# Two transformer blocks in float32 on one core: score pairs in one bank, the key transpose in its own bank, and reciprocals written broadcast

### What is the reference?

```python
def first_block(...):                      # 8 query heads, 2 key heads of 64; window 128
    att = sliding_window_attention(aq, ak, av, sinks)
    ret = retention_chunkwise(rq, rk, rv)  # 4 heads, keys 128, values 256, chunks of 128
    ret = head_group_norm(ret, gain) * silu(rg)
    merged = sigmoid(ga) * (att @ w_att_o) + sigmoid(gr) * (ret @ w_ret_o)
    x = x + merged @ w_out
    ...
# retention, one chunk of one head:
scores = (qi @ ki.T) * decay_intra
o = scores @ vi + (qi @ state) * decay_q
state = decay_chunk * state + (ki * decay_k).T @ vi
# window attention: query head h uses key head h // 4; a sink joins each softmax
scores = qb @ kb.T - slope * dist;  probs = softmax([scores, sink])[..., :-1];  out = probs @ vb
# second block: dilated attention of 8 heads, written as one softmax with biases
out = (exp(s - max) / sum) @ v
```

### Which lines change?

In the first attention, a pair was heads j and j+4 (the two key heads, on rows 0 to 63 and 64 to 127); it is now two neighbouring heads of one key head g, both on the same 64 rows, and their scores go to the two halves of one bank, which is freed once. The output projection's weights lose the matching permutation. The retention's key transpose gets a bank of its own ("rt"), which ScalarE frees with RKN; VectorE frees the scores' bank with STM, and ScalarE no longer waits for STM. On VectorE STM comes ahead of ON. In the second attention, VectorE's reciprocal writes ARB itself, with each sum read 64 times; ScalarE's copy (spread) is gone, and the reciprocal of u+1 comes behind scaled(u). The lines that only follow the new indices are cut.

```diff
         return slice(t * 128, t * 128 + 128)
 
-    A1 = [(t, j) for t in range(NT) for j in range(4)]
+    A1 = [(t, g, jp) for t in range(NT) for g in range(2) for jp in range(2)]
     R1 = [(t, h) for t in range(NT) for h in range(4)]
...
             b = open_bank(("rs", s))
             w.wait_ge(*qk_in(h, t))
-            e.matmul(PS[:, b, 0:128], qk(2 * h + 1, t), qk(2 * h, t), start=True, stop=True)
-            e.transpose(PS[:, b, 128:256], qk(2 * h + 1, t), ID[:, :]).then_inc(*bk.fill(("rs", s)))
+            e.matmul(PS[:, b, 0:128], qk(2 * h + 1, t), qk(2 * h, t),
+                     start=True, stop=True).then_inc(*bk.fill(("rs", s)))
+            b = open_bank(("rt", s))
+            e.transpose(PS[:, b, 0:128], qk(2 * h + 1, t), ID[:, :]).then_inc(*bk.fill(("rt", s)))
 
...
             if t < NT - 1:
                 b = open_bank(("rst", q))
+                w.wait_ge(*bk.out(("rt", q)))
                 e.matmul(PS[:, b, 0:256], RKN[:, q % 2, :], v, start=True, stop=True).then_inc(*bk.fill(("rst", q)))
...
 
         def att_scores(s):
-            t, j = A1[s]
+            t, g, jp = A1[s]
             lo = 128 if t == 0 else 0
+            rows = slice(64 * g, 64 * g + 64)
+            b = open_bank(("as", s))
             w.wait_ge(*c.at("xr0", "ak"))
             w.wait_ge(*queries_in(t))
-            b2 = [open_bank(("as", s, e2)) for e2 in range(2)]
             for e2 in range(2):
-                rows = slice(64 * e2, 64 * e2 + 64)
-                e.matmul(PS[:, b2[e2], lo:256], queries(j, t)[rows, :], AK[rows, (t - 1) * 128 + lo:(t + 1) * 128],
-                         start=True, stop=True).then_inc(*bk.fill(("as", s, e2)))
+                mm = e.matmul(PS[:, b, e2 * 256 + lo:e2 * 256 + 256], queries(2 * jp + e2, t)[rows, :],
+                              AK[rows, (t - 1) * 128 + lo:(t + 1) * 128], start=True, stop=True)
+            mm.then_inc(*bk.fill(("as", s)))
 
         def att_values(q):
-            t, j = A1[q]
+            t, g, jp = A1[q]
             b = open_bank(("apv", q))
             w.wait_ge(*bk.out(("at", q)))
             w.wait_ge(*c.at("xr1", "av"))
             for e2 in range(2):
                 k0 = 1 if t == 0 else 0
                 for kb in range(k0, 2):
-                    mm = e.matmul(PS[64 * e2:64 * e2 + 64, b, 0:128], AV[:, t - 1 + kb, 64 * e2:64 * e2 + 64],
+                    mm = e.matmul(PS[64 * e2:64 * e2 + 64, b, 0:128], AV[:, t - 1 + kb, 64 * g:64 * g + 64],
                                   PT[q % 2][:, blk(2 * e2 + kb)], start=(kb == k0), stop=(kb == 1))
...
             r, hc, key = i // 2, slice(h * 64, h * 64 + 64), ("pv", u)
             b = open_bank(key)
-            w.wait_ge(*c.at("c_ra", u))
+            w.wait_ge(*c.at("c_r", u))
             for e2 in range(2):
...
             if s < nr:
                 t, h = R1[s]
-                key = "rs", s
+                key = "rt", s
                 w.wait_ge(*bk.full(key))
-                w.wait_ge(*c.at("r_st", s))
                 if s >= 2:
                     w.wait_ge(*bk.full(("rst", s - 2) if R1[s - 2][0] < NT - 1 else ("ro", s - 2)))
-                e.activation(RKN[:, s % 2, :], PS[:, bk.at(key), 128:256], ACT.Copy,
+                e.activation(RKN[:, s % 2, :], PS[:, bk.at(key), 0:128], ACT.Copy,
                              scale=DECK[:, h:h + 1]).then_inc(*bk.free(key))
...
                              scale=AR[:, m:m + 1]).then_inc(*c.inc("a_sc0", q))
             if 0 <= a < n1:
-                t, j = A1[a]
-                lo, p, m = 128 if t == 0 else 0, a % 3, 2 * (a % 4)
+                t, g, jp = A1[a]
+                lo, p, m, h0 = 128 if t == 0 else 0, a % 3, 2 * (a % 4), 4 * g + 2 * jp
+                w.wait_ge(*bk.out(("as", a)))
                 for e2 in range(2):
-                    w.wait_ge(*bk.out(("as", a, e2)))
                     e.activation(PB[:, p, e2, lo:256], PB[:, p, e2, lo:256], ACT.Exp, scale=-1.0,
                                  bias=AM[:, m + e2:m + e2 + 1], accum_out=AS[:, m + e2:m + e2 + 1])
                 for e2 in range(2):
                     ex = e.activation(AE[:, m + e2:m + e2 + 1], AM[:, m + e2:m + e2 + 1], ACT.Exp,
-                                      bias=SINK[:, j + 4 * e2:j + 4 * e2 + 1])
+                                      bias=SINK[:, h0 + e2:h0 + e2 + 1])
                 ex.then_inc(*c.inc("a_e", a))
...
                          ACT.Copy).then_inc(*c.inc("c_rb", u))
 
-        def spread(u):
-            w.wait_ge(*c.at("c_r", u))
-            if u:
-                w.wait_ge(*bk.full(("pv", u - 1)))
-            r = AR[:, 2 * u % 8:2 * u % 8 + 2]
-            e.activation(ARB[:, :, :], bass.AP(r.tensor, r.offset, [r.ap[0], [1, 2], [0, 64]]), ACT.Copy).then_inc(
-                *c.inc("c_ra", u))
-
         def att_places(t, u):
...
                 exponentials(s)
                 beside(s)
-            if 0 <= u + 1 < N_EV:
-                spread(u + 1)
             if u >= 0:
...
 
             a = s - LAG_A
+            if s < nr:
+                h = R1[s][1]
+                key = "rs", s
+                w.wait_ge(*bk.full(key))
+                if s >= 2:
+                    w.wait_ge(*bk.full(("ro", s - 2)))
+                w.wait_ge(*c.at("decays", "all"))
+                e.tensor_tensor(STM[:, s % 2, :], PS[:, bk.at(key), 0:128], DECT[:, h, :],
+                                ALU.mult).then_inc(*bk.free(key))
             q = s - 2
...
                 e.tensor_scalar(ON[:, o, :], PS[:, bk.at(("ro", q)), 0:256], RS[:, sb + 6:sb + 7],
                                 RS[:, sb + 9:sb + 10], ALU.subtract, ALU.mult).then_inc(*bk.free(("ro", q)))
-            if s < nr:
-                h = R1[s][1]
-                key = "rs", s
-                w.wait_ge(*bk.full(key))
-                if s >= 2:
-                    w.wait_ge(*bk.full(("ro", s - 2)))
-                w.wait_ge(*c.at("decays", "all"))
-                e.tensor_tensor(STM[:, s % 2, :], PS[:, bk.at(key), 0:128], DECT[:, h, :],
-                                ALU.mult).then_inc(*c.inc("r_st", s))
             q = a - 1
...
                 e.reciprocal(AR[:, m:m + 2], AD[:, m:m + 2]).then_inc(*c.inc("a_r", q))
             if 0 <= a < n1:
-                t, j = A1[a]
-                lo, p, m = 128 if t == 0 else 0, a % 3, 2 * (a % 4)
+                t, g, jp = A1[a]
+                lo, p, m, h0 = 128 if t == 0 else 0, a % 3, 2 * (a % 4), 4 * g + 2 * jp
+                key = "as", a
+                w.wait_ge(*bk.full(key))
                 if a >= 3:
                     w.wait_ge(*bk.full(("at", a - 3)))
                 else:
                     w.wait_ge(*c.at(f"h{LAST_DONE[p]}_1", (0, NB0 - 1)))
                 for e2 in range(2):
-                    h, key = j + 4 * e2, ("as", a, e2)
-                    w.wait_ge(*bk.full(key))
-                    e.tensor_tensor_reduce(
-                        PB[:, p, e2, lo:256], PS[:, bk.at(key), lo:256], AB[:, h, lo:256],
-                        1.0, NSINK[:, h:h + 1], ALU.add, ALU.min, AM[:, m + e2:m + e2 + 1]).then_inc(*bk.free(key))
+                    h = h0 + e2
+                    mx = e.tensor_tensor_reduce(
+                        PB[:, p, e2, lo:256], PS[:, bk.at(key), e2 * 256 + lo:e2 * 256 + 256], AB[:, h, lo:256],
+                        1.0, NSINK[:, h:h + 1], ALU.add, ALU.min, AM[:, m + e2:m + e2 + 1])
+                mx.then_inc(*bk.free(key))
             q = s - 1
...
         def reciprocals(u):
             w.wait_ge(*c.at("c_e", 2 * u + 1))
-            m = 2 * u % 8
-            e.reciprocal(AR[:, m:m + 2], AS[:, m:m + 2]).then_inc(*c.inc("c_r", u))
+            sums = AS[:, 2 * u % 8:2 * u % 8 + 2]
+            e.reciprocal(ARB[:, :, :], bass.AP(sums.tensor, sums.offset, [sums.ap[0], [1, 2], [0, 64]])).then_inc(
+                *c.inc("c_r", u))
 
...
                 w.wait_ge(*bk.full(V_LAST))
                 e.memset(VR[1][64:128, :], 0.0).then_inc(*c.inc("c_z", 1))
-            if s % 2 == 0 and 0 <= u + 1 < N_EV:
-                reciprocals(u + 1)
+            if s == LAG_V - 1:
+                reciprocals(0)
             if u == N_EV - 1 and s % 2 == 0:
                 w.wait_ge(*bk.full(("t2", n2 - 1)))
                 for j in range(3):
                     gating_lo(j)
             if u >= 0 and s % 2 == 0:
                 scaled(u)
+                if u + 1 < N_EV:
+                    reciprocals(u + 1)
         n_split[0] = max(n_split[0], OPU[U["u_out2", 7]] + 1)
...
```

More of the change, by code:

```diff
@@ L1171, in slot @@
             if 0 <= q < n1:
-                t, j = A1[q]
+                t, g, jp = A1[q]
                 key = "apv", q
                 w.wait_ge(*bk.full(key))
-                e.activation(ATH[:, j, blk(t)], PS[:, bk.at(key), 0:128],
+                e.activation(ATH[:, 2 * g + jp, blk(t)], PS[:, bk.at(key), 0:128],
                              ACT.Copy).then_inc(*c.inc("a_hi", q))
@@ L1726, in slot @@
             if 0 <= q < n1:
```

(12 more changed lines are left out.)

### What did one profiled run look like?

The page is one execution under the profiler, slowest core; times in us unless marked ns, Lnnn a source line. Parts: engine busy times, 40 slices in busy tenths (PEclk is TensorE's granted clock), DMA queues, the critical chain, the costliest instruction groups (busy, mean ns, idle before and its releaser), DMA issues.

```text
span 2610.6 us, 35619 instructions
## 1 busy us (share of the span) xinstructions
PE 2573.4 (99%) x13266; PEld 2150.9 (82%) x13266; DVE 1549.4 (59%) x2567; ACT 1041.8 (40%) x2057; POOL 1221.2 (47%) x973
## 2 busy tenths in 40 slices
PE   8999999999999999999999999999999999999998
PEld 7888888777888988888888878989888888888886
DVE  4325555685535554454698751158757666577787
ACT  4132334584223422232344541159734222254443
POOL 1447878354535465565221764548534444200204
PEclk9999999999999999999999999999999999999999
DMA  4545767705551222222752344233143333374534
GB/s 178 194 178 210 259 224 258 282 18 170 191 196 66 73 89 81 80 82 73 276 195 93 109 146 181 95 62 83 26 140 113 112 115 102 113 256 133 188 100 166
DMA packets 162617, 372.35 MB, mean 143 GB/s; under 512 B 21477, under 2 KB 42597, under 8 KB 158821
## 3 DMA queue, kind: packets, MB, share of 16 engines
q1 hardware_dynamic: 162446, 370.08, 41.3%
HBM read 267.94 MB, written 101.83 MB: 142 GB/s over the span
## 4 chain that ended last, share of the span: by engine, by line
PE 89%; DVE 3%; ACT 3%; POOL 3%; issue 1%; DMA 1%; SPq 0%; POOLq 0%; DVEq 0%; ACTq 0%
PE PS L829 13%; PE PS L831 13%; PE PS L832 13%; PE PS L882 6%; PE PS L884 6%; PE PS L883 6%; PE PS L657 4%; PE PS L660 4%; PE PS L659 4%; PE PS L635 4%; PE PS L637 4%; PE PS L636 4%; PE PS L992 1%; PE PS L1003 1%; ACT P L1460 1%
## 5 line engine op out<-in xcount | busy, mean ns | idle before, releaser
L2299 POOL TENSOR_TENSOR WL<-WRAW,WH 128x512 fp32r<-128x512 f32 (+1 forms) x146 | 246.9, 1692 | 328.5 <-ACT WH L1062 328.4
L829 PE MATMUL PS<-HH,WL 128*128 128x512 f32 (+1 forms) x928 | 349.1, 376 | 5.0 <-DVE HS L1901 3.1
L832 PE MATMUL PS<-HH,WH 128*128 128x512 f32 (+1 forms) x928 | 347.5, 374 | 0.0
L831 PE MATMUL PS<-HL,WH 128*128 128x512 f32 (+1 forms) x928 | 347.4, 374 | 0.0
L1576 DVE TENSOR_TENSOR WL<-TS,WH 128x512 fp32r<-128x512 f32 x216 | 227.4, 1062 | 185.2 <-ACT WH L1062 185.0
L882 PE MATMUL PS<-WH,DAL 128*128 128x512 f32 x756 | 294.4, 389 | 1.0 <-DVE WL L1859 1.0
L884 PE MATMUL PS<-WH,DAH 128*128 128x512 f32 x756 | 294.1, 389 | 0.0
L883 PE MATMUL PS<-WL,DAH 128*128 128x512 f32 x756 | 294.1, 389 | 0.0
L2492 POOL TENSOR_TENSOR X<-X,DV 128x512 f32<-128x512 f32 x56 | 90.1, 1635 | 354.7 <-DVE DV L1971 270.3
L1062 ACT ACTIVATE WH<-TS 128x512 fp32r<-128x512 f32 x216 | 130.9, 623 | 202.6 <-POOL TS L2315 198.7
L829 PEld LDWEIGHTS PS<-HH,WL 128*128 128x128 f32 x928 | 174.6, 188 | 36.9 <-DVE HS L1901 3.3
(11 more groups left out here) (416 smaller groups left out, 6189.1 us busy)
## 6 DMA issues: line engine op xcount, KB each, us to landing
WRAW<-in_u_f SPq DMA_DIRECT2D x56, 512.0 KB, 3.9
WRAW<-in_u_in SPq DMA_DIRECT2D x54, 512.0 KB, 4.4
WRAW<-scr_t SPq DMA_DIRECT2D x52, 512.0 KB, 3.7
scr_h<-HS SPq DMA_DIRECT2D x96, 256.0 KB, 2.2
WRAW<-in_u_gu SPq DMA_DIRECT2D x44, 512.0 KB, 3.5
scr_t<-TTa SPq DMA_DIRECT2D x19, 1024.0 KB, 4.1
WRAW<-in_u_out SPq DMA_DIRECT2D x24, 512.0 KB, 3.5
scr_x<-X SPq DMA_DIRECT2D x24, 512.0 KB, 4.9
```

What stands on the lines that cost most here:

```text
L829: e.matmul(PS[:, b, 0:wd], wl[:, blk(kk)], op_moving(q, kk, c0, wd, 0), start=(kk == 0), stop=False)
L831: e.matmul(PS[:, b, 0:wd], wh[:, blk(kk)], op_moving(q, kk, c0, wd, 1), start=False, stop=False)
L832: mm = e.matmul(PS[:, b, 0:wd], wh[:, blk(kk)], op_moving(q, kk, c0, wd, 0), start=False, stop=(kk == 3))
L2299: e.tensor_tensor(lo, raw, hi.bitcast(F32), ALU.subtract).then_inc(*c.inc("w_lo_p", i))
```

### How long did it take before?

| what | before |
|---|---|
| time, median of 3 runs | 2612.51 us (2608.45 to 2612.62) |
| time of the profiled execution | 2612.51 us |
| its span in the trace | 2610.6 us |
| TensorE (PE) busy | 2573.4 us, 99% |
| VectorE (DVE) busy | 1549.4 us, 59% |
| ScalarE (ACT) busy | 1041.8 us, 40% |
| GpSimd (POOL) busy | 1221.2 us, 47% |
| granted TensorE clock, mean | 0.998 |

### Faster or slower?

New time over old: 1.0066, so slower.

| | before | after |
|---|---|---|
| time, median of 4 runs | 2612.57 us (2608.45 to 2612.69) | 2629.49 us (2628.80 to 2629.88) |
| span of the profiled execution | 2610.6 us | 2627.6 us |
| TensorE busy | 2573.4 us | 2585.5 us |
| VectorE busy | 1549.4 us | 1576.7 us |
| ScalarE busy | 1041.8 us | 1031.7 us |

The change makes the kernel slower: the ratio is 1.0066, 95% interval 1.0052 to 1.0081, and the medians differ by 16.9 us.

What follows compares the result with a forecast made beforehand. TensorE, busy almost without a break, was taken as the bound, so additions to its queue lengthen the run. 2612.5 + 9.3 (first attention) - 1.3 (second attention) = 2620.5 us, range 2613 to 2627.

Steps and rivals of the forecast that it cites:

- the term of the second attention: Second attention: VectorE writes ARB directly, ScalarE loses its copy; TensorE waited for ARB only 1.6 us, so 1.3 us gained.
- the mechanism: First attention: score matmuls on the same row half no longer overlap, 0.22 to 0.43 us more in each slot.
- the sum: First attention: 0.31 us for 28 full slots and half of it for four, 9.3 us more.
- The second clue for the first attention: First attention, VectorE: ON, now behind STM, ends near 561.2 us and frees L743's bank, where L743 started at 560.93.
- The counter-case: Gaps hide behind longer matmuls, freed ScalarE and earlier STM remove waits: about 2611 us; chances same 0.23, faster 0.07.

### Why was the prediction wrong: the term of the second attention?

**The cause of the slowdown.** Two costs add up to 16.9 us (2612.57 to 2629.49 us). In the first attention the two score matmuls of a slot now lie on the same 64 rows and no longer overlap; with the second attention put back, this part alone costs 9.2 us. In the second attention the reciprocal, now written to 128 columns in place of two, takes VectorE 0.79 us more for each pair of steps; with the first attention left as before, this part alone costs 7.7 us. The 95% intervals of the two are 5.2 to 12.0 and 4.4 to 10.2 us, so that they add up to the tenth is chance.

**First attention: the mechanism was right, the sum in part by luck.** The forecast was that two score matmuls on different row halves overlap, that on the same half they run one after the other, and that this costs 0.22 to 0.43 us per slot; it took 0.31 us for 28 slots and half of it for four, 9.3 us in all. The kernel with this part alone was 9.2 us slower. From the start of the scores to the start of the next matmul it was 0.64 us before and is 1.06 us after, 0.42 us more: the upper end, as the gap behind the scores stayed. With only the pairing changed in the kernel before, the slot took 4.28 us in place of 3.86 us and the kernel 11.9 us more. This agrees with the Trainium skill, "TensorE: Matmul & The Clock Gate", section "Packing small matmuls — row/col tiling", by which matmuls in distinct row groups run concurrently. The sum came out because two errors nearly cancel: 0.31 us was too little for most slots, and the early slots cost almost nothing. 28 times 0.42 and 4 times 0.21 us would be 12.6 us. In the trace the slots from the ninth on do grow by 0.42 us each, 90.2 to 99.8 us from the ninth scores to the last. But the first eight, for which this reckoning gives 2.5 us, grow by 0.3 us only: there TensorE waited 1.6 us in all for VectorE's ON in the kernel before and 0.2 us after, so the longer slots fill time that was lost before.

**The second clue for the first attention did not count.** The forecast held that ON, now behind STM, points to the same delay. With ON put back ahead of STM the kernel took 2629.57 us, and the step behind the scores stayed at 1.06 us. The late ON hides behind the serial scores.

**Second attention: this step failed.** The forecast was a gain of 1.3 us, because ScalarE loses a copy and TensorE had waited only 1.6 us for ARB; it measured a loss of 7.7 us. The forecast left out what VectorE's new instruction costs. The reciprocal takes 0.161 us for two columns, 0.253 us for 16 and 0.953 us for 128: (953 - 253) / 112 = 6.3 ns for each column. It is the division that is long and not the writing of 128 columns: spread by a copy, they took 0.23 us where GpSimd was idle. The section "First, the fixed hardware budget" of "VectorE: DVE Perf Modes" in the Trainium skill says that the reciprocal is an iterative division with a repeat count of 8; no run here shows the count. Per pair of steps the wide reciprocal is 0.79 us more on an engine that had idled 26.1 us over some 31 pairs in front of the scaling, 0.84 us each, most of it a wait for ScalarE. The added work stands behind the scaling, and that idle time fell by 14.7 us only, while VectorE's work grew by 24.0 us. VectorE was busy 118.9 of 153.3 us before and is busy 142.9 of 160.0 us after. Its copies of the transposed probabilities stand behind the reciprocal, and TensorE waits 7.7 us for them. With the reciprocal written to 16 columns at the same place, which leaves the division out for most columns, the kernel took 2618.70 us and these waits fell to 0.2 us. So it is the instruction's time that costs, and not the place behind the scaling as such. The low share of ScalarE's copy in TensorE's waits told what could be won, not what the copy's replacement would cost. That gain may be real: with ScalarE's copy gone and the reciprocal short, the kernel was 6.9 us above the kernel before, against 9.2 us with the second attention put back; but the intervals overlap.

**The counter-case** (gaps hiding behind longer matmuls, the remaining waits removed, 2611 us) did not occur but for the waits in the first eight slots. The gap behind the scores is as long as before: by an estimate from 0.43 us for two full-height instructions, four in a row hold the queue for 0.86 us, and 1.06 us was measured.

**What stays open.** The first attention's part cost 2.7 us less than the pairing alone, with overlapping intervals. In the traces the stage differs by 0.6 us between the two, which is the order of ON and STM: with the new banks, but ON put back ahead of STM, the stage is as long as with the pairing alone (128.6 us). Where the other 2 us come from is not shown. Pairs on different rows with both scores in one bank were not tried, nor was the wide reciprocal ahead of the scaling, where VectorE idles.

### What carries over to other kernels?

When work moves from one engine to another, cost the new instruction at its full width and set it against the idle time that the receiving engine has in each round of that stage, and look at what stands behind it in that engine's order. Two half-height score matmuls held TensorE's queue for 0.64 us here on different rows and for 1.06 us on the same rows: see how long the pair holds the queue before regrouping heads. A stage in which TensorE was busy 97% of the time still lost time to VectorE when that engine's share rose from 78% to 89%.

### What did the runs show of the hardware that was not expected?

Spreading two values over 128 columns from SBUF on VectorE took 0.23 us as a copy and 0.29 us as a two-input maximum in the eight cases each in which GpSimd was idle. Beside GpSimd it took up to 1.37 and 1.43 us; one such copy ended at 1812.11 us, 0.08 us behind GpSimd's running instruction. The wide reciprocal took 950 to 954 ns in all 32 cases, beside GpSimd or not. This agrees with the Trainium skill, "SBUF — State Buffer", section "SBUF: two separate sides": a pair of ports that VectorE and GpSimd share is locked for the whole instruction, and VectorE needs it in a two-port mode or, against a GpSimd instruction that reads SBUF, with two SBUF inputs. In which mode the copy ran no run shows. So neither attempt at a cheaper spreading (2632.57 and 2632.01 us) was faster than the wide reciprocal that it replaced (2629.49 us).
